# Routing search split over two token halves, router in column groups, gate rows stored earlier, and some reordering in two other stages

### What does this kernel compute?

```python
def _stream(x, cond, ...):
    for l in range(DEPTH):                       # 2
        sh1, sc1, gt1, sh2, sc2, gt2 = adaln(cond, w_ada[l], b_ada[l])
        h = modulate(rms_norm(x, g_norm[l, 0]), sh1, sc1)
        mix = ...                                # layer 0: attention and mLSTM, layer 1: HGRN2
        x = x + gt1[:, None, :] * mix
        h = modulate(rms_norm(x, g_norm[l, 1]), sh2, sc2)
        x = x + gt2[:, None, :] * expert_choice_moe(h, w_router[l], ...)

def adaln(cond, w, b):
    return jnp.split(jax.nn.silu(cond) @ w + b, 6, axis=-1)

def expert_choice_moe(h, w_router, w_gate, w_up, w_down):
    cap = CAPACITY_FACTOR * T // N_EXPERTS       # 128 of 1024 sample tokens, 16 of 128 prompt tokens
    aff = jax.nn.softmax(h @ w_router, axis=-1)  # 16 experts
    gate, idx = lax.top_k(jnp.swapaxes(aff, 1, 2), cap)
    xin = h[bidx, idx]
    ...                                          # SwiGLU of each expert on its tokens
    return jnp.zeros_like(h).at[bidx, idx].add(y)
```

### What does the change do?

- **Router.** The weights are the stationary operand, padded to 32 columns, and four of the eight k-tiles share the array in column groups; the partial sums are copied out, and nine products with a 128 x 16 matrix add the four groups and turn the logits at once.
- **Search.** Sample scores lie in 48 rows of 512: rows 0 to 15 the first half of the tokens, rows 32 to 47 the second half. The sixteen rounds take the 128 largest of each half. Then the second half's list, reversed, is compared with the first half's, element by element, and the larger of the two is kept with its index.
- **Gate rows.** The rows of gate 1 are turned, copied and stored in the middle of the ada pieces instead of after them (gates stage and route stage of layer 0).
- **Gates stage.** ScalarE takes three pieces before the first Exp instead of two, and nine before the second instead of eight.
- **First stage.** Half of the transposes of the first four token tiles go between ada pieces 2 and 3, and ScalarE squares token tiles 4 to 6 between those two pieces.

```diff
+def ada_bias(K, pool, s, ada, q0, lo, hi):
+    b_ada = PARAMS["b_ada"][0]
+    a, n = (q0 + lo) * 4, (hi - lo) * 4
+    for r in range(STREAMS):
+        pool.tensor_tensor(K.ada[:, r, a:a + n], ada.raw[:, lo:hi].rearrange("p i f r -> p r (i f)")[:, r], K.par[:, b_ada + a:b_ada + a + n],
+                           ALU.add).then_inc(s["ada_added"], 1)
+
+
 def ada_pool(K, pool, s, ada, q0, scales, gate_layer):
 
 
+    gn = PARAMS["g_norm"][0]
+    done = 0
+    if gate_layer is not None:
+        pool.wait_ge(s["ada_cols"], 2)
+        ada_bias(K, pool, s, ada, q0, 0, 2)
+        done = 2
+        pool.wait_ge(s["ada_gate_out"], 1)
+        for r in range(STREAMS):
+            pool.dma_start(K.gate1_rows[gate_layer, r].rearrange("(k p) -> k p", p=P), ada.gate[:, r * P:(r + 1) * P]).then_inc(s["ada_kept"], 16)
     pool.wait_ge(s["ada_cols"], ada.n)
-    b_ada, gn = PARAMS["b_ada"][0], PARAMS["g_norm"][0]
-    a, n = q0 * 4, ada.n * 4
-    for r in range(STREAMS):
-        pool.tensor_tensor(K.ada[:, r, a:a + n], ada.raw[:].rearrange("p i f r -> p r (i f)")[:, r], K.par[:, b_ada + a:b_ada + a + n],
-                           ALU.add).then_inc(s["ada_added"], 1)
-    pool.wait_ge(s["ada_added"], 2)
-    for i, (l, j, _) in enumerate(scales):
+    ada_bias(K, pool, s, ada, q0, done, ada.n)
+    pool.wait_ge(s["ada_added"], done + 2)
+    for i, (l, j) in enumerate(scales):
         c, g0 = l * 48 + (3 * j + 1) * KT, gn + (l * 2 + j) * KT
         for r in range(STREAMS):
             pool.tensor_scalar(ada.tmp[:, i, r], K.ada[:, r, c:c + KT], 1.0, None, ALU.add).then_inc(s["ada_added"], 1)
-        pool.wait_ge(s["ada_added"], 2 + 4 * i + 2)
+        pool.wait_ge(s["ada_added"], done + 2 + 4 * i + 2)
         for r in range(STREAMS):
             pool.tensor_tensor(K.scale[:, l, j, r, :], ada.tmp[:, i, r], K.par[:, g0:g0 + KT], ALU.mult).then_inc(s["ada_added"], 1)
-    pool.wait_ge(s["ada_added"], 2 + 4 * len(scales))
+    pool.wait_ge(s["ada_added"], done + 2 + 4 * len(scales))
     if gate_layer is not None:
-        pool.wait_ge(s["ada_gate_out"], 1)
-        for r in range(STREAMS):
-            pool.dma_start(K.gate1_rows[gate_layer, r].rearrange("(k p) -> k p", p=P), ada.gate[:, r * P:(r + 1) * P]).then_inc(s["ada_kept"], 16)
         pool.wait_ge(s["ada_kept"], 32)
 
 
 def ada_gate_turn(K, pe, s, ada, l):
     pe.wait_ge(s["ada_added"], 2)
-    a = ada.bank * PIECE
+    a = ada.gate_bank * PIECE
     for r in range(STREAMS):
         mm = pe.transpose(K.ps[0:KT, a + r * P:a + (r + 1) * P], K.ada[:, r, l * 48 + 16:l * 48 + 24], K.c("ident"))
     mm.then_inc(s["ada_gate"], 1)
...
-                    if l == 0 and t == 4:
-                        ada_pool(K, pool, s, ada, 0, [(0, 0, 0)], None)
+                    if l == 0 and t == 7:
+                        ada_pool(K, pool, s, ada, 0, [(0, 0)], None)
                     rms_factors(pool, s, stat, half_down[:], t)
 
             @block.scalar
@@ -383,10 +393,11 @@
                     for i in range(2):
                         ada_scalar(K, act, s, ada, i, K.w_used, i + 1)
                 for t in range(NT):
-                    if l == 0 and t == 4:
-                        for i in range(2, ADA_FIRST):
-                            ada_scalar(K, act, s, ada, i, K.w_used, i + 1)
-                        ada_columns(K, act, s, ada, ADA_FIRST - 1)
+                    if l == 0 and t in (4, 7):
+                        i = 2 if t == 4 else 3
+                        ada_scalar(K, act, s, ada, i, K.w_used, i + 1)
+                        if i == 3:
+                            ada_columns(K, act, s, ada, i)
...
+                        if i == 2:
+
+                            for t in range(4):
+                                pe.wait_ge(s["scaled"], t + 1)
+                                for k in range(4, KT):
+                                    pe.transpose(K.ps[:, k * PIECE + t * P:k * PIECE + (t + 1) * P], xt[:, t, k * P:(k + 1) * P], K.c("ident"))
                     ada_turn(K, pe, s, ada, ADA_FIRST - 1)
                     pe.wait_ge(s["ada_cols"], ADA_FIRST)
                 for t in range(4):
                     pe.wait_ge(s["scaled"], t + 1)
-                    for k in range(KT):
+                    for k in range(KT if l else 4):
                         mm = pe.transpose(K.ps[:, k * PIECE + t * P:k * PIECE + (t + 1) * P], xt[:, t, k * P:(k + 1) * P], K.c("ident"))
                     mm.then_inc(s["turned"], 1)
...
-        ada = AdaBuffers(K, ctx, "gate", ADA_GATES, 3)
+        ada = AdaBuffers(K, ctx, "gate", ADA_GATES, 3, 7)
...
-                piece(0)
-                piece(1)
+                for i in range(3):
+                    piece(i)
                 act.wait_ge(s["abs"], 1)
                 act.activation(a[:], a[:], ACT.Exp, scale=-1.0).then_inc(s["exped"], 1)
                 act.wait_ge(s["exped"], 1)
                 act.activation(a[:], a[:], ACT.Ln, bias=1.0).then_inc(s["log"], 1)
 
-                for i in range(2, 8):
+                for i in range(3, 9):
                     piece(i)
+                    if i == 5:
+                        ada_gate_copy(K, act, s, ada)
                 act.wait_ge(s["rows_ready"], 1)
                 act.activation(a[:], m[:], ACT.Exp, scale=-1.0).then_inc(s["em"], 1)
-                for i in range(8, ADA_GATES):
+                for i in range(9, ADA_GATES):
                     piece(i)
                 ada_columns(K, act, s, ada, ADA_GATES - 1)
...
-                ada_gate_copy(K, act, s, ada)
...
+                    if i == 4:
+                        ada_gate_turn(K, pe, s, ada, 0)
                 ada_turn(K, pe, s, ada, ADA_GATES - 1)
                 pe.wait_ge(s["small"], 1)
                 pe.wait_ge(s["em"], 1)
@@ -1199,7 +1219,6 @@
                             at = kind * PIECE + (r * NT + c) * 4
                             mm = pe.transpose(K.ps[:, at:at + 4], src[:, r, c * P:(c + 1) * P], K.cst[0:4, 0:4])
                 mm.then_inc(s["turned"], 1)
-                ada_gate_turn(K, pe, s, ada, 0)
...
+    G, ROWS, HALF = 32, 48, T_S // 2
+    LO, HI = slice(0, E), slice(32, 48)
     with ExitStack() as ctx:
         def sb(name, shape, dt=F32):
             return ctx.enter_context(nc.sbuf_tensor(f"route{l}_{name}", shape, dt))
-        s = K.sems(f"route{l}", "logits", "steps", "less_max", "exped", "aff", "affT", "picked", "columns",
+        s = K.sems(f"route{l}", "logits", "partial", "router_in", "copied", "sum4", "gaps", "cleared", "steps", "less_max", "exped", "aff", "affT", "picked", "columns",
                    "p_picked", "p_stored", "p_in", "p_index", "xp_in0", "xp_in1", "xp_turned", "xp_out", "spread", *ADA_SEMS, *[f"late{i}" for i in range(2)])
         e, st = sb("e", [P, NT, E]), sb("stat", [P, 3, NT])
-        aff = sb("aff", [E, T])
-        val, idx = sb("val", [E, CAP]), sb("idx", [E, CAP], U32)
-        idxf = sb("idxf", [E, CAP_S])
+        wide_e = sb("wide_e", [P, 5, ROWS])
+        router, sum4, part = sb("router", [P, KT, G]), sb("sum4", [P, E]), sb("part", [P, T])
+        aff, aff_p = sb("aff", [ROWS, HALF]), sb("aff_p", [E, T_P])
+        val, idx = sb("val", [ROWS, CAP_S]), sb("idx", [ROWS, CAP_S], U32)
+        val_p, idx_p = sb("val_p", [E, CAP_P]), sb("idx_p", [E, CAP_P], U32)
+        turned_val, idxf = sb("turned_val", [ROWS, CAP_S]), sb("idxf", [ROWS, CAP_S])
+        low, cols = sb("low", [P, E]), sb("cols", [P, 2, ROWS])
         sent = sb("sent", [E, 3, CAP_P])
...
-                for t in range(NT):
+
+                pe.wait_ge(s["router_in"], 1)
+                for c in range(3):
                     for k in range(KT):
-                        mm = pe.matmul(K.ps[:, t * E:(t + 1) * E], K.hT[:, k, t * P:(t + 1) * P], K.w_router[:, l, k],
-                                       start=(k == 0), stop=(k == KT - 1))
+                        g = G * (k % 4)
+                        mm = pe.matmul(K.ps[g:g + G, c * PIECE:c * PIECE + 384], router[:, k], K.hT[:, k, c * 384:(c + 1) * 384],
+                                       start=(k < 4), stop=(k >= 4))
+                    mm.then_inc(s["partial"], 1)
+                pe.wait_ge(s["sum4"], 1)
+                for c in range(3):
+                    pe.wait_ge(s["copied"], c + 1)
+                    for t in range(3 * c, 3 * c + 3):
+                        mm = pe.matmul(K.ps[:, 3 * PIECE + t * E:3 * PIECE + (t + 1) * E], part[:, t * P:(t + 1) * P], sum4[:],
+                                       start=True, stop=True)
                 mm.then_inc(s["logits"], 1)
-                pe.wait_ge(s["aff"], 1)
-                for t in range(NT):
-                    mm = pe.transpose(K.ps[0:E, PIECE + t * P:PIECE + (t + 1) * P], e[:, t], K.c("ident"))
+                pe.wait_ge(s["aff"], 3)
+                for t in range(4):
+                    mm = pe.transpose(K.ps[0:ROWS, t * P:(t + 1) * P], wide_e[:, t], K.c("ident"))
```

(95 more changed lines are left out.)

### What does the profiler show before the change?

One profiled execution on the slowest core, in us unless ns is written; L12 is line 12 of the kernel. 1 busy time (PEld: TensorE's weight loads), 2 busy tenths in 40 slices (PEclk: granted clock), 3 DMA queues, 4 the chain that ended last, 5 costly groups with the idle time before them and its releaser, 6 DMA issues. The chain is left out here.

```text
span 4328.3 us, 59447 instructions
## 1 busy us (share of the span) xinstructions
PE 3646.0 (84%) x23470; PEld 3285.7 (76%) x23470; DVE 1251.0 (29%) x1931; ACT 1064.5 (25%) x2261; POOL 322.2 (7%) x472
## 2 busy tenths in 40 slices
PE   6999567745977999999979999677779479999996
PEld 4988566534455999999879998567654479999996
DVE  3111555455234000000031111677742520000001
ACT  3111455444111111121131111355511111111112
POOL 1000332100000000000010000000000000000001
PEclk8999878876967999999989999798889589999998
DMA  7221110431535878788722211111122257887875
GB/s 256 87 85 68 43 30 11 166 132 40 183 123 212 290 260 286 257 281 289 268 91 85 87 65 48 68 48 59 54 94 106 82 177 272 290 280 252 274 274 185
DMA packets 324983, 677.28 MB, mean 156 GB/s; under 512 B 20033, under 2 KB 43234, under 8 KB 324826
## 3 DMA queue, kind: packets, MB, share of 16 engines
q1 hardware_dynamic: 297406, 581.45, 37.3%
q0 software_dynamic: 24960, 93.10, 7.9%
q10 hardware_dynamic: 2496, 1.03, 0.1%
HBM read 592.29 MB, written 83.76 MB: 156 GB/s over the span
## 5 line engine op out<-in xcount | busy, mean ns | idle before, releaser
L1991 PE MATMUL ps<-moe_xT,weights 128*128 128x144 f32 x8192 | 1019.2, 287 | 7.1 <-DVE moe_acc L2111 3.8
L1991 PEld LDWEIGHTS ps<-moe_xT,weights 128*128 128x128 f32 x8192 | 1012.5, 191 | 9.5 <-issue 5.4
L2015 PE MATMUL ps<-moe_hid,weights 128*128 128x144 f32 x4096 | 510.3, 287 | 1.4 <-DVE moe_hid L2098 1.4
L2015 PEld LDWEIGHTS ps<-moe_hid,weights 128*128 128x128 f32 x4096 | 503.4, 190 | 4.4 <-DVE moe_hid L2098 1.9
L2098 DVE TENSOR_TENSOR moe_hid<-moe_silu,ps 128x144 f32<-128x144 f32 x256 | 77.9, 304 | 1376.2 <-ACT moe_silu L2062 1376.2
L2062 ACT ACTIVATE moe_silu<-ps 128x144 f32<-128x144 f32 x256 | 74.5, 291 | 931.4 <-PE ps L1991 931.4
L1664 PE MATMUL ps<-weights,hT 128*128 128x512 f32 x576 | 264.7, 621 | 20.6 <-DVE out_tmp L1691 16.3
L653 PE MATMUL ps<-in_c_h_hi,in_c_w_hi 128*128 (+1 forms) x768 | 261.3, 340 | 13.0 <-DVE weights_lo L624 11.2
L653 PE MATMUL ps<-hT_lo,in_c_w_hi 128*128 (+1 forms) x768 | 259.6, 338 | 0.0
L653 PE MATMUL ps<-in_c_h_hi,weights_lo 128*128 (+1 forms) x768 | 257.5, 335 | 0.0
L1664 PEld LDWEIGHTS ps<-weights,hT 128*128 128x128 f32 x576 | 113.5, 199 | 163.0 <-issue 140.3
(11 more groups left out here) (417 smaller groups left out, 5296.8 us busy)
## 6 DMA issues: line engine op xcount, KB each, us to landing
weights<-in_w_gate_e SPq DMA_DIRECT2D x64, 2048.0 KB, 9.1
weights<-in_w_up_e SPq DMA_DIRECT2D x64, 2048.0 KB, 14.0
weights<-in_w_down_e SPq DMA_DIRECT2D x64, 2048.0 KB, 10.2
weights<-in_w_ada SPq DMA_DIRECT2D x16, 2048.0 KB, 17.3
weights<-in_w_in_c SPq DMA_DIRECT2D x10, 2048.0 KB, 8.5
feature_rows<-in_c_stage SPq DMA_DIRECT2D x96, 192.0 KB, 1.9
route_late<-in_w_ada SPq DMA_DIRECT2D x8, 2048.0 KB, 9.3
weights<-in_w_in_ab SPq DMA_DIRECT2D x7, 2048.0 KB, 20.2
```

The source lines that it names most:

```text
L1991: mm = pe.matmul(K.ps[:, a:a + CAP], K.W[:, slot, k, col:col + P], xT[:, k, :], start=(k == 0), stop=(k == KT - 1))
L2015: mm = pe.matmul(K.ps[:, DN[dt % 2]:DN[dt % 2] + CAP], K.W[:, slot, k, col:col + P], hid[:, k, :], start=(k == 0), stop=(k == KT - 1))
```

### How fast was the old version?

| | |
|---|---|
| median of 3 runs | 4334.73 us (4327.89 to 4334.75) |
| the profiled execution's own time | 4329.95 us |
| its span in the profile | 4328.3 us |
| TensorE matmul busy | 3646.0 us (84%) |
| VectorE busy | 1251.0 us (29%) |
| ScalarE busy | 1064.5 us (25%) |
| GpSimd busy | 322.2 us (7%) |
| mean granted TensorE clock | 0.9 of full speed |
| DMA | 677.28 MB, mean 156 GB/s |

### What did the forecast say?

The prediction took both routing stages to be bound by one chain with nothing beside it, which the next stage waits for. Savings of 43 (layer 1), 21 (layer 0) and 3 us (gates) sum to 67, giving 4267 us, range 4251 to 4284.

### What happened to the run time?

The kernel now needs 1.7% less time.

The changed kernel took 4259.44 us (median of 4 runs, 4251.47 to 4261.85) against 4334.74 us for the kernel before on the same chip (4 runs, 4327.89 to 4338.36). The ratio is 0.983 with a 95% interval of 0.9819 to 0.9841: 75 us faster. The profiled execution spans 4249.8 us, 78.5 us less than the 4328.3 us of the one before; it is the fastest of its four runs, 8 us under their median.

The account below looks back on a forecast made before the run.

Parts of the forecast that it names:

- Layer 1, forecast 43 us: Route stage of layer 1: router 18, search 25, transposes and copies 1, less 1.5 for the merge, 43 us saved.
- The search term: Route stage of layer 1: 47 operations on VectorE each 0.54 us shorter at 512 scores, 25 us saved of 60.8.
- The merge behind it: Route stage of layer 1, after the split search: joining the two halves' lists adds about 1.5 us.
- The shorter transposes and copies: Route stage of layer 1: shorter transposes and copies save 1 us more.
- The router, forecast 31 to 13 us: Each route stage: 24 products 8.2 us at half clock, 1 us set-up, 4 us copies and summing products; 18 us saved.
- Layer 0, forecast 21 us: Route stage of layer 0: 18 us from the router and about 3 us from the early gate store, 21 us saved.
- the late pieces set the end of this stage: Route stage of layer 0: they last from 1296.5 to 1345.4 whatever the search takes, and gain the router's 18 us.
- the tail behind them: End of layer 0's route stage: the early gate store takes about 3 us from it.
- Gates stage, forecast 3 us: End of the gates stage: early store saves up to 7 us, but next loads queue behind output weights; 3 us saved.
- First stage, forecast 0: First stage: half the transposes move into a wait, but squares ahead of the last piece wait for tokens; 0 saved.

### Why was the prediction right on the time, with two steps wrong?

The forecast was 4267 us, from 43 us saved in the routing of layer 1, 21 us in that of layer 0 and 3 us in the gates stage; the measured time was 4259.4 us, inside the range of 4251 to 4284. The main cause of the 75 us is the shorter chain in the two route stages: 45.8 us in layer 1 and 23.0 us in layer 0, of the 78.5 us between the two traces. The router gives over half of that and acts in both layers (21.1 and 22.2 us with it replaced alone); the search gives 24 us and acts in layer 1 alone. The total came out 8 us below the forecast because the router's and the gates stage's terms were put too low; in layer 0 two errors cancelled in part.

**Layer 1, forecast 43 us, measured 45.8.** The kernel before, with only its router replaced, had a route stage 22.2 us shorter there; with only its search split it was 24.4 us shorter. The search term was sized from two rows, MAX8 over 128 scores 0.28 us and over 1024 scores 1.22 us, put at 0.68 us for 512 on a straight line; it ran at 0.69 us, and 47 such operations went from 60.8 to 35.9 us, 24.9 us saved of 25 forecast. That the rows spread over 48 partitions instead of 16 cost nothing. The merge behind it added 1.6 us (from the index cast to the next stage 3.8 us against 2.2), forecast 1.5. The shorter transposes and copies between the logits and the first search of sample scores gave 1.7 us (7.7 to 6.0), forecast 1.

**The router, forecast 31 to 13 us, measured 31 to 10.** This term was sized 3 us too small per layer. The forecast took the half clock throughout for 24 products (8.2 us) and 4 us for the copies and summing products behind them. They took 6.7 us and 2.2 us. The clock did rise on the way: after the change,

```profile
3349.00:3353.00 4.00, 4.00 (x28) 1.30 (x32) 0.03 (x1) 0.48 (x1) 0.00 (x0) 0.50 1.05 397
3353.00:3357.00 4.00, 4.00 (x37) 2.07 (x29) 0.00 (x0) 1.75 (x3) 0.00 (x0) 0.84 1.04 382
3357.00:3361.00 4.00, 1.48 (x12) 1.09 (x11) 1.82 (x9) 0.81 (x2) 0.00 (x0) 1.00 0.03 7
```

(us, busy of PE, PEld, DVE, ACT, POOL, then granted clock, DMA share, GB/s) it is 0.50, the 1.2 GHz level, then mostly the 2.4 GHz level and 1.00 from 3357. In the old router it never rose:

```profile
3381.00:3393.00 12.00, 12.00 (x58) 12.00 (x58) 0.00 (x0) 0.94 (x1) 0.00 (x0) 0.50 0.78 294
3393.00:3405.00 12.00, 12.00 (x58) 12.00 (x58) 0.00 (x0) 0.00 (x0) 0.00 (x0) 0.50 0.01 1
```

TensorE was busy without a break at 0.50, with 58 passes in 12 us, one every 0.207 us; each of those passes loads 128 columns of tokens to multiply 16 columns of weights. With the weights as the loaded operand there are 48 passes of 384 columns. Taking the column groups away again, and nothing else, made the 24 products last 18.3 us instead of 6.7 and the two route stages 9.5 and 12.1 us longer. VectorE then had the logits 21.6 us after the stage's start, against 10.0 with the groups and 30.9 in the old router: 11.6 us come from four groups side by side and 9.3 us from the swap of operands. By an estimate these 9.3 us are the clock's: without groups a pass came every 0.64 us at 0.50 and every 0.32 us at 1.00, so the 48 passes at 0.50 throughout would take 30.7 us, as long as the old router's 30.9. At the half clock the groups made sixteen passes 3.6 times shorter (2.86 us against 16 times 0.64). The Trainium skill (TensorE: Matmul & The Clock Gate, Part 3: Packing small matmuls — row/col tiling) says that products whose outputs lie in different 32-partition slices run side by side in the array, and gives 2.38 times for three of them. The trace agrees, with 3.6 times for four here. The Trainium skill (TensorEngine Tiling (Array Packing), When to Use Tiling) names the pair of steps used here, the swap of operands with four column tiles for 32 columns. The weights here have 16 columns, padded to 32, and the two together took the router from 31 to 10 us.

**Layer 0, forecast 21 us, measured 23.0.** The step that the late pieces set the end of this stage, whatever the search takes, was right: with only the search split, this stage took 109.7 us against 109.8, and VectorE idled 31.0 us behind the search. With only the router replaced it got 21.1 us shorter. In the full change the late pieces begin 19.2 us sooner after the stage's start, take 1.1 us less, and the tail behind them is 2.7 us shorter (3.0 us against 5.7), forecast 3. One price was left out, the store and reload of the picked prompt indices among the weight transfers. The picked prompt indices are now stored 15.8 us after the stage's start instead of 38.6, 22.8 us sooner, but from their store to their use it took 7.4 us (1244.54 to 1251.93) instead of 3.8 (1279.89 to 1283.64), which leaves the 19.2. The DMA engines were full up to the store after the change (share 1.05 in 1238 to 1244 us, 0.84 in 1244 to 1250, weights coming in) and empty in the kernel before (0.00 in 1272 to 1280 us). The other traces go the same way: with only the router replaced the share was 1.05 around the store and the way took 6.9 us; in the changed kernel without column groups, whose store came 28.1 us after the stage's start, the share ahead of it was 0.00 and the way took 3.6 us. So the 3.6 us lost here cancelled the 3 us by which the router was put too low: that the late pieces' start fits the forecast (19.2 us sooner, 18 forecast) is partly luck.

**Gates stage, forecast 3 us, measured 7.8: this step was wrong.** The forecast had 7 us saved at the end of the stage by storing the gate rows early, and 4 of them given back because the first loads of the mLSTM stage would queue behind two weight pieces. With only the early store in place, the stretch from the last copy to the next stage fell from 8.7 to 1.2 us, but VectorE's first wait for the mLSTM loads grew only from 9.65 to 10.17 us: 0.5 us was given back there. Why so little is not shown; these loads had taken nearly as long before, when the stage began 12.5 us after the weight pieces were issued (860.81 to 873.28) and not 4.8 us after (858.46 to 863.28). The gates and mLSTM stages together say the same between executions in which the mLSTM stage had the same mean granted clock: 280.7 us (only the router replaced) and 274.0 us (only the store moved) at 0.64, 276.3 us (the kernel before) and 269.5 us (the changed kernel without column groups) at 0.66, so 6.7 and 6.8 us for the early store. The new order of ScalarE's pieces is not needed for that gain. It was not run alone, but no effect of it can be seen: from the stage's first row to its last copy it took 58.2 and 58.4 us with the old order in two executions that reached the stage at 806 us, 60.1 us in two that reached it at 801 us, and 58.0 and 58.7 us with the new order.

**First stage, forecast 0, measured 0.2: the number was right, the step behind it wrong.** The forecast had half of the transposes move into a wait of TensorE. There was hardly a wait to fill: before the change TensorE waited 0.80 us for the last ada piece, and afterwards the moved transposes stood in front of that piece's products. The two runs of products before the change and after it:

```profile
33.78 1.92 PE L243 MATMUL ps<-weights,condT 128*32 128x512 f32 x16 [0.80 <-DMA weights<-in_w_ada]
```

```profile
33.47 3.43 PE L427 MATMUL ps<-consts_sb,nx 128*128 128x128 f32 x16
...
36.83 1.92 PE L243 MATMUL ps<-weights,condT 128*32 128x512 f32 x16
```

The products began 3.05 us later (36.83 against 33.78). ScalarE's squares of token tiles 4 to 6, which the forecast named as the price, ended just before these products did: ScalarE waited 0.26 us for them. Behind the last piece TensorE had 1.97 us of transposes left instead of 5.38, but began them at 40.89 instead of 37.84. So what was saved behind the piece was spent ahead of it, and the next stage's first load of gates is issued at 60.90 us instead of 61.09.

**What stays open.** The three parts alone sum to 38.4 + 21.5 + 6.8 = 66.7 us, and the whole change measured 75.3; each of the four figures carries about 4 to 7 us of interval, so the 8.6 us between them are within the noise and cannot be assigned. The new order of ScalarE's pieces and the first stage were not run alone. Stages that no edit touched moved as well: the gates stage was reached at 801.3 and 800.8 us with only the router or only the store changed, at 806.5 us before, though the same work is done ahead of it in all three. The mLSTM stage took 207.7 us after the change at a mean granted clock of 0.69, 209.4 before at 0.66, and 212.0 and 212.7 us at 0.64 in the runs of the router and of the gate store alone. The 1.6 us that it shows as gain, and the 2.2 us of the stages up to the gates, are within that.

### What carries over to other kernels?

When a product has a thin side (16 columns here) and runs alone on the critical path, load the thin operand and stream the wide one, and put the contraction tiles into different 32-partition groups with a summing product behind: the router went from 31 to 10 us, 11.6 us of it by the groups. By the estimate above the swap alone gained only through a clock that rose, so do not count on it without the groups. A top-k made of MAX8, index search and replacement pays by the length of its rows and not by the number of rows, so cut the rows in two on idle partitions and merge, but only where the search is last: in layer 0 the same split gave 0.1 us. At the end of a stage look for a small store issued after everything else: moving one forward took 7.5 us off a tail, and its give-back has to be read from the next stage's first wait, not assumed.

### What did the runs show of the hardware that I had not expected?

- A VectorE MAX8, index search or replacement took the same on 48 partitions as the straight line through the 16-partition rows gives: 0.69, 0.68 and 0.67 us at 512 elements, against 0.28 us at 128 and 1.22 us at 1024 for MAX8.
- In the old router TensorE was busy from 3381 to 3405 us with the granted clock at 0.50 in every stretch. In the new one the clock rose from 0.50 to 1.00 within the stage, both with the groups (0.84 in 3353 to 3357 us) and without (0.85 in 3365 to 3369 us). TensorE was busy without a break in both routers; why the clock rose in one of them only is not shown.
- The store and reload of the prompt picks took 7.4 and 6.9 us where the DMA engines were full ahead of it (share 1.05), and 3.8 and 3.6 us where they were empty (0.00).
- The mLSTM stage, untouched, took between 207.7 and 212.7 us as its mean granted clock lay between 0.69 and 0.64: 5 us from one execution to the next, nearly as much as the whole gate store is worth.
